# A decoder block with 32 experts: expert slots by halves, matmuls in the routing, final weight spread by TensorE

**Trace summary.** The page is one execution under the profiler, slowest core; times in us unless marked ns, Lnnn a source line. Parts: engine busy times, 40 slices in busy tenths (PEclk is TensorE's granted clock), DMA queues, the critical chain, the costliest instruction groups (busy, mean ns, idle before and its releaser), DMA issues.

```text
span 1621.3 us, 22719 instructions
## 1 busy us (share of the span) xinstructions
PE 1250.8 (77%) x9409; PEld 848.7 (52%) x9409; DVE 579.2 (36%) x992; ACT 383.7 (24%) x549; POOL 15.3 (1%) x49
## 2 busy tenths in 40 slices
PE   7999999999999999875755755755755655645854
PEld 6888888888888888742422422422422422412522
DVE  6766776767767654400200200201101102002012
ACT  6444343443434335310100100100100100100101
POOL 0000000000001000000000000000000000000000
PEclk9999999999999999898977978987978888887978
DMA  7655555555555586999999999999999999999996
GB/s 260 194 172 176 156 162 176 158 179 157 158 180 184 187 307 238 362 382 423 428 426 426 427 424 427 427 424 428 426 425 427 425 428 427 424 428 427 422 427 251
DMA packets 151222, 526.31 MB, mean 325 GB/s; under 512 B 11232, under 2 KB 77056, under 8 KB 117888
## 3 DMA queue, kind: packets, MB, share of 16 engines
q1 hardware_dynamic: 146112, 523.04, 81.9%
q10 hardware_dynamic: 5056, 2.50, 0.5%
HBM read 523.42 MB, written 2.10 MB: 324 GB/s over the span
## 4 chain that ended last, share of the span: by engine, by line
PE 52%; DMA 45%; DVE 1%; issue 1%; SPq 1%; ACT 0%; DVEq 0%; ACTq 0%
DMA wslot<-in_w 44%; PE pair L1006 12%; PE pair L1008 12%; PE pair L1007 12%; PE pair L1317 7%; PE four L1261 2%; PE pair L1339 2%; PE four L1101 1%; PE four L1352 1%; DMA wslot<-in_w_in 1%; SPq L571 0%; PE four L1071 0%; PE four L1105 0%; PE four L1089 0%; DVE resid L1882 0%
## 5 line engine op out<-in xcount | busy, mean ns | idle before, releaser
L1317 PE MATMUL pair<-wslot,gates 128*32 128x256 f32 x4096 | 315.6, 476 | 244.5 <-DMA wslot<-in_w 244.5
L1317 PEld LDWEIGHTS pair<-wslot,gates 128*32 128x32 f32 x4096 | 172.3, 136 | 392.2 <-issue 350.4
L1456 DVE TENSOR_TENSOR w_lo<-wslot,w_hi 128x2048 fp32r<-128x2048 f32 x107 | 244.1, 2288 | 47.9 <-ACT w_hi L697 47.1
L697 ACT ACTIVATE w_hi<-wslot 128x2048 fp32r<-128x2048 f32 x107 | 204.8, 1914 | 146.9 <-DMA wslot<-in_w_in 60.9
L1006 PE MATMUL pair<-w_hi,act_hi 128*128 128x512 f32 x576 | 229.1, 398 | 0.0
L1799 DVE SCALAR_TENSOR_TENSOR qa<-qa,pair 128x128 f32<-128x128 f32 x32 | 9.2, 288 | 607.7 <-ACT qa L915 607.7
L1008 PE MATMUL pair<-w_hi,act_lo 128*128 128x512 f32 x576 | 224.7, 390 | 0.0
L1007 PE MATMUL pair<-w_lo,act_hi 128*128 128x512 f32 x576 | 224.1, 389 | 0.0
L1339 PE MATMUL pair<-wslot,qa 128*32 128x512 f32 x992 | 120.0, 612 | 33.7 <-ACT qa L917 18.0
L915 ACT ACTIVATE qa<-pair 128x128 f32<-128x128 f32 x32 | 8.9, 277 | 512.5 <-PE pair L1317 512.5
L1006 PEld LDWEIGHTS pair<-w_hi,act_hi 128*128 128x128 f32 x576 | 108.2, 188 | 23.4 <-issue 2.7
(11 more groups left out here) (263 smaller groups left out, 1050.3 us busy)
## 6 DMA issues: line engine op xcount, KB each, us to landing
wslot<-in_w SPq DMA_DIRECT2D x191, 2048.0 KB, 32.2
wslot<-in_w_in SPq DMA_DIRECT2D x43, 1024.0 KB, 5.1
wslot<-in_w_in SPq DMA_DIRECT2D x128, 256.0 KB, 3.6
wslot<-in_w_out SPq DMA_DIRECT2D x16, 1024.0 KB, 5.1
wslot<-in_w_br_attn SPq DMA_DIRECT2D x8, 1024.0 KB, 5.0
wslot<-in_w_br_hgrn SPq DMA_DIRECT2D x8, 1024.0 KB, 5.1
resid<-in_x SPq DMA_DIRECT2D x4, 512.0 KB, 7.7
resid<-in_x SPq DMA_DIRECT2D x2, 1024.0 KB, 8.5
```

The lines of the kernel that those rows point to most:

```text
L697: nc.scalar.activation(w_hi[u % UNITS][:, :, :], w_raw[:, u % UNITS], ACT.Copy).then_inc(hi_ready, 1)
L1317: last = nc.tensor.matmul(hp[c * SL:(c + 1) * SL, 0:2 * P], xg[:, kk, q * SL:(q + 1) * SL], wslot[:, at:other + 1:other - at, k * CH + c * ...
L1456: nc.vector.tensor_tensor(w_lo[u % UNITS][:, :, :], w_raw[:, u % UNITS], w_hi[u % UNITS][:, :, :].bitcast(F32), ALU.subtract)\
```

**Timings so far.**

| | before |
|---|---|
| median of 3 runs | 1622.39 us |
| profiled execution | 1623.19 us |
| its span in the trace | 1621.3 us |
| TensorE busy | 1250.8 us (77%) |
| VectorE busy | 579.2 us (36%) |
| ScalarE busy | 383.7 us (24%) |
| chain that ended last, by engine | PE 52%, DMA 45% |
| loads of expert weights (`wslot<-in_w`) | 191 of 2048 KB, 32.2 us from issue to landing |
| load of the final weight (`norm_g<-in_final_norm_g`) | 1 of 1024 KB, 12.7 us from issue to landing |

**Computes.**

```python
hn = rmsnorm(h, moe_norm_g)
# 4 groups of 8 experts: top-1 group, then the top 2 experts in it, for each token
p_group = softmax(xf @ w_rg + b_rg); group = argmax(p_group)
e_logits = (xf @ w_re + b_re) of that group
top_p, top_i = top_k(softmax(e_logits), 2)
weights = p_sel_group * top_p / sum(top_p)
# every expert e, on the tokens that chose it: w1, w3 (2048 x 512), w2 (512 x 2048)
hb = silu(xb @ w1[e]) * (xb @ w3[e])
y = hb @ w2[e]
h = h + sum over the two experts of weights * y
return rmsnorm(h, final_norm_g)
```

**Modification.** Slots are loaded and given back by halves (4 k of w1 or w3, one k of w2), with six steps an expert instead of four. In the first quarter of a group the gather is done in parts of 6, 6 and 4 k, each ahead of 4 k of w13 (the last ahead of 8). Six matmuls of 256 columns are put between the logits and the ranks; nothing reads their result. The final weight is loaded as four rows of 512 into four partitions, early, and spread over the 128 partitions by four matmuls in the last group and four copies on ScalarE; the rows of the residual are taken into PSUM one quarter later. The waits on `loaded` and `quarter_used` that are not shown are renumbered in the same way.

```diff
 GX = P // SL
 GROUPS = NE // GX
 LIST = 16
+PARTS = 6
+WARM = 6
 BIG = 1000.0
 
 
...
 
         lgT = cst[:, K_LEV:K_LEV + T]
         fold = cst[:, K_LEV + T:K_LEV + T + NL]
+        fin_g = cst[0:NC, K_LEV + T + NL:K_LEV + T + NL + CH]
 
         work = wslot[:, 4:6, :].rearrange("p a n -> p (a n)")
         at = [0]
...
                     sp.dma_start(w_raw[:, u % UNITS], w[:, part * KU:(part + 1) * KU, bass.ds(c * CH, CH)])\
                         .then_inc(unit_in[u % UNITS], 16)
 
-            def load_expert(e, s, at, ahead=0):
+            def load_half(e, s, at, h, ahead=0):
 
                 if s < 4:
-                    src = (w1_p, w3_p)[s % 2][ahead:NE][bass.ds(e, 1), :, (s // 2) * KS:(s // 2 + 1) * KS, :]
-                    dst = slot(at)
+                    k = (s // 2) * KS + h * KU
+                    src = (w1_p, w3_p)[s % 2][ahead:NE][bass.ds(e, 1), :, k:k + KU, :]
+                    dst = slot(at)[:, h * KU:(h + 1) * KU, :]
                 else:
-                    src = w2_k[ahead:NE][bass.ds(e, 1), :, 2 * (s % 2):2 * (s % 2) + 2, :]
-                    dst = slot_w2(at)
+                    k = 2 * (s % 2) + h
+                    src = w2_k[ahead:NE][bass.ds(e, 1), :, k:k + 1, :]
+                    dst = slot_w2(at)[:, h:h + 1, :]
                 sp.dma_start(dst, src.rearrange("a p k n -> (a p) k n")).then_inc(loaded[at], 16)
+
+            def load_expert(e, s, at):
+                for h in range(2):
+                    load_half(e, s, at, h)
 
             def first_load(at):
                 n = RING.index(at)
...
             for at in (5, 7):
                 first_load(at)
 
-            def load_next(e, j):
-
-                sp.wait_ge(quarter_used, e * 4 + (4 * (j // LOADS) + (1, 1, 2, 2, 3, 4)[j % LOADS]))
+            def load_next(e, j, h):
                 n = j + SLOTS
-                load_expert(e, n % LOADS, slot_of(n), ahead=n // LOADS)
+                load_half(e, n % LOADS, slot_of(n), h, ahead=n // LOADS)
+
+            def wait_used(e, q, part):
+                sp.wait_ge(part_used, e * PARTS + (q * PARTS + part))
+
+            def load_for(e, q, js):
+                for first in (0, 2):
+                    for h in range(2):
+                        wait_used(e, q, first + h + 1)
+                        for j in (first, first + 1):
+                            if j in js:
+                                load_next(e, q * LOADS + j, h)
+                for j in (4, 5):
+                    if j in js:
+                        wait_used(e, q, j + 1)
+                        for h in range(2):
+                            load_next(e, q * LOADS + j, h)
             with sp.Fori(0, NE - 2 * GX + 1, GX) as e:
-                for j in range(GX * LOADS):
-                    load_next(e, j)
-            for j in range(GX * LOADS - SLOTS - 1):
-                load_next(NE - GX, j)
-            sp.wait_ge(quarter_used, (NE - GX) * 4 + 4 * 2 + 2)
+                for q in range(GX):
+                    load_for(e, q, range(LOADS))
+            for q in range(GX - 2):
+                load_for(NE - GX, q, range(LOADS))
+            load_for(NE - GX, GX - 2, (0, 1, 2))
             at = slot_of(GX * LOADS - 1)
             for k, there in ((2, loaded[at]), (3, last_in)):
                 sp.dma_start(slot_w2(at)[:, k % 2, :], w2_k[NE - 1][:, k, :]).then_inc(there, 16)
...
 
             act.dma_start(wr[:, :, 0:NG], w_router_group[0].rearrange("(k p) n -> p k n", p=P)).then_inc(r_in, 16)
             act.dma_start(wr[:, :, NG:NR], w_router_expert[0].rearrange("(k p) n -> p k n", p=P)).then_inc(r_in, 16)
+            act.dma_start(fin_g, final_norm_g.rearrange("(c n) -> c n", c=NC)).then_inc(g3_in, 16)
             act.dma_start(br[:, 0:NG], b_router_group[0:1, :].to_broadcast([P, NG])).then_inc(r_in, 16)
             act.dma_start(br[:, EG:NL], b_router_expert[0:1, :].to_broadcast([P, NE])).then_inc(r_in, 16)
             for c in range(1, NC):
...
             nc.scalar.activation(lgT[0:NR, :], four[0:NR, 2, 0:T], ACT.Copy).then_inc(lgT_copied, 1)
             for b in range(TB):
                 hn_copy(NC - 1, slice(b, b + 1))
-            act.wait_ge(hg_ready, NC + 1)
-            act.dma_start(norm_g[:, :], final_norm_g.rearrange("(a d) -> a d", a=1).to_broadcast([P, D])).then_inc(g3_in, 16)
 
             act.wait_ge(r_exp_in, 1)
             nc.scalar.activation(small[:, 0:10], small[:, 0:10], ACT.Exp).then_inc(r_exp, 1)
...
                 for q in range(GX):
                     hp = pair[0][:, q % 2, :]
                     yp = pair[1][:, q % 2, :]
-                    act.wait_ge(quarter_used, g * (4 * GX) + (4 * q + 2))
+                    act.wait_ge(part_used, g * (PARTS * GX) + (PARTS * q + 4))
                     act.wait_ge(ghid_ready, g * GX + q + ONE)
+                    if closing and q == 1:
+                        for c in range(NC):
+                            act.wait_ge(g3_spread, c + 1)
+                            nc.scalar.activation(norm_g[:, c * CH:(c + 1) * CH], four[:, c, :], ACT.Copy).then_inc(g3_ready, 1)
                     nc.scalar.activation(geh, hp[:, 0:P], ACT.Tanh, scale=0.5).then_inc(ge_exp, 1)
                     act.wait_ge(ghT_ready, g * GX + (q + 1) + ONE)
                     nc.scalar.activation(ghT, hp[:, 2 * P:3 * P], ACT.Copy, scale=0.5).then_inc(ghT_copied, 1)
                     if closing and q == GX - 1:
                         break
-                    act.wait_ge(quarter_used, g * (4 * GX) + (4 * q + 4))
+                    act.wait_ge(part_used, g * (PARTS * GX) + (PARTS * q + 6))
                     for c in (0, 1):
                         nc.scalar.activation(yg[q * SL:(q + 1) * SL, c * CH:(c + 1) * CH], yp[c * SL:(c + 1) * SL, :],
                                              ACT.Copy).then_inc(yg_act, 1)
...
             last.then_inc(logit_ready, 1)
             pe.wait_ge(logit_read, TB)
 
+            for _ in range(WARM):
+                nc.tensor.matmul(pair[0][:, 1, 0:T], ident, cst[:, K_ATT:K_ATT + T], start=True, stop=True)
             pe.wait_ge(mask_ready, 1)
             tri, ones = cst[:, K_TRI:K_TRI + P], cst[:, K_ONE:K_ONE + P]
             rank, total = pair[1][:, 0, 0:TB * NE], pair[1][:, 1, 0:NE]
...
             nc.tensor.matmul(total, ones, rmask[:, 0, :], start=True, stop=False)
             nc.tensor.matmul(total, ones, rmask[:, 1, :], start=False, stop=True).then_inc(total_ready, 1)
 
-            def wait_load(g, n):
-
-                pe.wait_ge(loaded[slot_of(n)], g * (16 * GX * LOADS // SLOTS) + 16 * (n // SLOTS + 1))
+            def wait_load(g, n, short=0):
+
+                pe.wait_ge(loaded[slot_of(n)], g * (32 * GX * LOADS // SLOTS) + (32 * (n // SLOTS + 1) - short))
             def group(g, closing=False):
 
                 pe.wait_ge(hn_placed, NC - 1 + TB)
                 pe.wait_ge(ghs_ready, g * 2 + 2)
                 pe.wait_ge(scattered, g * (2 * NC) + ONE)
-                def gather(half):
-                    for k in range(half * KS, (half + 1) * KS):
+                def gather(first, end):
+                    for k in range(first, end):
                         for b in range(TB):
                             last = nc.tensor.matmul(flat4[:, k * P:(k + 1) * P], hn_k[:, b, k * P:(k + 1) * P],
                                                     ghs[:, b, :], start=(b == 0), stop=(b == TB - 1))
...
                     for b, c in in_psum[NC:]:
                         take_rows(b, c)
                         scatter_early(last_part(b, c), b, c, False)
-                gather(0)
+                gather(0, 6)
                 for q in range(GX):
                     hp = pair[0][:, q % 2, :]
                     yp = pair[1][:, q % 2, :]
 
                     if closing and q == 1:
+                        pe.wait_ge(g3_in, 16)
+                        for c in range(NC):
+                            nc.tensor.matmul(four[:, c, :], bc(ident[0:NC, c:c + 1], [NC, P]), fin_g, start=True, stop=True)\
+                                .then_inc(g3_spread, 1)
+                    if closing and q == 2:
+                        pe.wait_ge(g3_ready, NC)
                         for c in range(NC):
                             take_rows(0, c)
                     if closing and q == GX - 1:
...
                                     hp[c * SL:(c + 1) * SL, 0:2 * P], xg[:, kk, q * SL:(q + 1) * SL],
                                     wslot[:, at:other + 1:other - at, k * CH + c * P:k * CH + (c + 1) * P],
                                     start=(kk == 0), stop=(kk == KD - 1))
-                        last.then_inc(quarter_used, 1)
-                        if q == 0 and half == 0:
-                            gather(1)
-                            turn_weights()
+                            if kk % 4 == 3:
+                                last.then_inc(part_used, 1)
+                            if q == 0 and kk == 3:
```

(20 more changed lines are left out.)

**Forecast.** Transfer of expert weights was taken to bound the kernel from about 700 us. 2.5 us from the final weight plus 3.2 us from the hole, less 0.3 us for added transfers, gave 1617.0 us, range 1614.5 to 1621.5.

**Effect.** Run time stayed within half a per cent, up by 0.33%.

The changed kernel takes 1628.33 us (median of 7 runs, 1627.89 to 1628.74) against 1622.38 us before: ratio 1.0033, 95% interval 1.0024 to 1.0042. It is slower by 5.95 us between the medians, where 1617.0 us had been predicted. The profiled execution's span grew by 5.2 us, from 1621.3 to 1626.5 us. A k is one of the 16 rows of 512 columns (2 KB) that each partition holds of w1 or w3. The slots of w2 are loaded by halves, but still given back whole (in `load_for`, both halves of loads 4 and 5 of an expert wait on one step); only the slots of w1 and w3 are also given back by halves.

The account below looks back on a forecast made before the run.

Parts of the forecast that it names:

- The bound: From about 700 us to the end of the loads, expert weight transfer bounds the kernel: DMA share 1.01, 426 GB/s.
- The failed step: Up to the first new load: 2.5 us from the final weight plus 3.2 us from the hole gain 5.7 us.
- The other side that was named: In the load queues: 191 more transfers at 0.05 us each would lose 9.6 us, ending near 1626 us; small chance.
- the hint behind it: In the load queues: a DMA share over 1.00 hints that completion writes overlap with data; no size given.
- The hole: Between 688 and 694 us, all slots full: first halves free 5.6 us earlier, shrinking it from 4.0 to about 0.8 us.
- The final weight: Ahead of the hole: its spread takes 1 MB out of the transfers, so the preloads end 2.5 us sooner.
- The clock: In the first gather: added matmuls keep it up, so first halves take 4.6 us; if it falls, 6.8 us.
- The tail: Behind the last landing of the loads: as long as before.

**Why the prediction was wrong.**

The main cause of the outcome: cutting the expert loads by k halves the contiguous row of w1 and w3 from 16 KB to 8 KB, and rows of 8 KB stream at 422 GB/s where the mix with rows of 16 KB streams at 426. The stretch from the first loads to the last is nothing but this stream, so the loss goes to the end in full. Some 386 MB are still to come when the slots are full (402.7 MB of expert weights, less the eight slots' 16.8), and from 900 to 1500 us 253.21 MB passed where 255.75 did before: that is an estimated 9.1 us. Two runs show the cause from both sides. With rows of 8 KB alone put into the kernel before, in as many transfers as before, the rate fell to 422 GB/s and the kernel took 1632.55 us against 1622.89, 0.60% more. With the changed kernel's slots loaded and given back whole, and all else of the change in place, the rate was 426 GB/s again and the kernel took 0.9993 of its time before. Most of the gain that was forecast came as well, and is the smaller of the two.

- **The bound.** The forecast said that from 700 us on the transfer of expert weights is the bound, at DMA share 1.01. Right, before and after. It follows that a loss of 1% in the rate costs 1% of 900 us, and the forecast took the rate of 426 GB/s as given.
- **The failed step.** "The sum is 2.5 + 3.2 = 5.7 us, bounded by the bytes from there on" (2.5 us for the megabyte of the final weight that no longer passes ahead of the loads, 3.2 us of the stretch in which no transfer ran): the bytes stayed, their rate did not. The sum had no term for the shape of the transfers, a loss of an estimated 9.1 us. The diff shows it (`k:k + KU` in place of 8 k), and the trace of before held its price: stretches of w2 with rows of 8 KB went at 422.0 GB/s, stretches of w1 and w3 with rows of 16 KB at 428.4.
- **The other side that was named.** The forecast feared twice as many transfers at 0.05 us each, ending near 1626 us. The time it gave is near the measured 1628.3, but by luck, as the mechanism is another: in the kernel before, loads of w1 and w3 in 2 MB made of 8 KB rows gave 1.0060 of its time, 1 MB transfers of 8 KB rows 1.0059, and from 900 to 1500 us 253.13 and 253.21 MB passed. Twice the transfers cost nothing that shows; rows cut in two do. The small chance was right, but the hint behind it, that a DMA share over 1.00 shows completion writes overlapping with data, is not what the share says: from 1000 to 1200 us before, the data packets alone, 615 and 314 ns each in the mean, add up to a share of 1.007, and the completion packets to 0.002. It is data packets that overlap with each other.
- **The hole.** This is the stretch near 690 us in which all slots are full and no transfer runs. Forecast: first halves given back 5.6 us earlier, the hole shrunk from 4.0 to 0.8 us. Measured: 685.99 against 691.65 us, 5.7 us earlier, and 0.8 us left. With halves for the first expert alone and long rows elsewhere the kernel took 0.9975 of its time before (1619.06 against 1622.89 us, interval 0.9966 to 0.9985): 3.8 us of the 5.4 forecast. Of the rest, 0.7 us went right behind the hole, where the rate was 389 GB/s from 694 to 700 us and 410 to 710 us at a DMA share near 1.00.
- **The final weight.** Forecast: the preloads end 2.5 us sooner. The hole of the run with slots given back whole begins about 2 us earlier than before. It does not help by itself: that kernel was level with before (0.9993, interval up to 1.0002), since the wait for the first release only grew.
- **The clock.** Forecast: kept up by the added matmuls. The granted clock is 1.00 from 676 to 690 us in all five kernels that have them, and falls to 0.50, the 1.2 GHz level, in the three without; a record of the first gather costs 0.12 instead of 0.21 us. No run leaves them out alone, so it is likely but not shown that they are what keeps the clock.
- **The tail.** Forecast: unchanged. In the changed kernel the time from the last landing to the end was 19.6 us (1606.88 to 1626.5) against 18.7 before (1602.57 to 1621.3). The last 16 matmuls, which add the experts' result to the residual, ran at a granted clock of 0.67 and then 0.50 there and took 3.6 us, against 2.0 us at 1.00 before. That is one profile; in the changed kernel with slots whole they ran at 1.00.

The changed kernel's balance by these parts, in us: rows +9.1, hole -3.2, final weight -2.5, tail +0.9, together +4.3, against +5.2 in the spans. About 0.7 of the missing 0.9 us is the slow stretch right behind the hole, 388 and 413 GB/s from 694 to 710 us where before had 431 and 419; its cause stays open. The medians differ by 5.95 us; the profiled execution of before was 0.8 us above its median.

The Trainium skill, in "DMA: Bandwidth & Descriptors", section "Why small descriptors are slow (HBM only)", names a fixed cost of about 3 cycles for each packet and 32 bytes of descriptor metadata. The direction agrees with the runs. With the fabric clock of 850 MHz that the same page gives in "Where 436 GB/s comes from", the 3 cycles are an estimated 3.5 ns; the trace of before gives 9.3 ns for each further row, and the measurement decides. The same skill, in "Perfetto Trace Analysis", section "DMA Optimizations", speaks of overhead for each transfer under 2 KB. The runs bear on another size, that of the rows inside transfers of 1 and 2 MB, and there going from 16 to 8 KB cost 1% of the rate.

**What to carry to other kernels.**

Where a queue is saturated for hundreds of microseconds, price the shape of a transfer, its contiguous row above all, before the time of its release: 1% of the rate outweighs a hole of some microseconds that occurs once. Cut transfers only where the queue runs dry, here six loads of 191, and keep the long rows elsewhere. Two row lengths in one saturated queue of a trace already measure what a cut will cost.

**What the runs showed of the hardware that was not expected.**

- Two transfers of 64 neighbouring partitions in place of one of 128 took the stream from 426 to 237 GB/s and the kernel from 1624 to between 2382 and 2515 us, with the DMA share still at 1.01: the packets took 1.8 times as long (16 KB rows 1.11 us in the mean instead of 0.61). The Trainium skill, "DMA: Bandwidth & Descriptors", section "Rules for kernel authors", says of transfers to disjoint partition halves that they share the same engines either way, so they are not worth the bother; in these runs they did harm, and the measurement decides. Its section "The descriptor swizzle" has 8 engines write each half of the partitions in a transfer to all 128. That 16 engines crowd on one half's ports would fit a rate near one half (237 of 426 is 0.56); no run here tested it.
- Twice the transfers, at 1 MB each, cost nothing that shows in a full queue: with rows of 8 KB, 384 transfers gave 1.0059 of the time before and 193 gave 1.0060.
- A further row costs a DMA engine about 9 ns beside its bytes (two of 8 KB against one of 16 KB), an estimate from two row lengths.
- Right after the stretch without transfers the rate was low at a DMA share near 1.00 (388 GB/s from 694 to 700 us, 413 to 710 us), in the two kernels that gave back the first slots by halves. Why is open.
